# Loading the weights from the output projection on in pairs of tiles

## The chip, the cores and the metric

The program runs on the 8 cores of one Trainium2 chip, each with its own copy of the inputs in memory. The metric is the device time of the slowest core, in microseconds; lower is better. Each core has TensorE (matrix products), VectorE, ScalarE, GpSimd and SyncE (which here only issues transfers), and 16 DMA engines that move data between memory and the core.

## The reference

One layer of an encoder on 512 tokens of width 2048, all in float32: RMS norm, forgetting attention (4 heads of 256, causal, with a learned decay), residual, RMS norm, SwiGLU of width 5632, residual, RMS norm.

```python
h = _rmsnorm(x, norm_mix)
proj = h @ w_in                                   # q, k, v and one forget logit per head
logits = q @ k.T / sqrt(d) + cum[t] - cum[s]      # s <= t
y = _merge_heads(softmax(logits) @ v) @ w_out
x = x + y
h = _rmsnorm(x, norm_ffn)
g, u = h @ w_gate, h @ w_up
x = x + (silu(g) * u) @ w_down
out = _rmsnorm(x, final_norm)
```

## The kernel before

Every core computes 64 of the 512 tokens and needs all weights for them. The weights are cut into 164 tiles of 128 partitions by 2048 float32 (1 MB, 8 KB to a partition), laid out in memory in the order of their use: tiles 0 to 7 are for q, 8 to 15 for k, 16 to 23 for v, 24 to 31 for the output projection, 32 to 119 for gate and up, 120 to 163 for down. A tile holds two units of work for TensorE. `raw` is a store of 20 slots of one tile each, through which all weights go once; four more loads of a tile's size, "xT", bring the transposed input of all tokens through the same slots.

The attention is computed without keys and values of the other tokens being made: queries are multiplied with the k weights, the result is scored against the transposed input, and the probabilities weigh the input, which then goes through the v weights. `turn_x` turns the transposed input back (from then on its slot is free), `weigh` (L896) makes the weighed input and `value` (L905) multiplies it with a unit of v weights. `project`, `gate_up` and `down` all use `products` (L677), which works on one unit: four products of 128x512, of two column halves of the array side by side. The results of the halves are folded together by `fold_rows` (L683).

The order of the loads is written out by `loads()` (L56). `placed()` (L85) plans at build time which slot each load gets: the first 20 loads fill the slots, and each later one takes the slot whose present holder is free first by the estimate `freed_at` (L73). SyncE issues all loads, in this order, on one queue. Ahead of each it waits for two things: that the earlier holder of the slot has been used (`until_used`, on `unit_used`, which TensorE counts up by one with each unit, or on `x_back` for a transposed-x load), and that the load three places before it has landed (`WINDOW`), so that no more than three are under way:

```python
if BEFORE[load] is not None:
    until_used(BEFORE[load])
if at >= WINDOW:
    landed = LOADS[at - WINDOW]
    sp.wait_ge(slot_in[SLOT[landed]], 16 * LANDINGS[landed])
```

The last tile is loaded in two halves. TensorE waits ahead of each unit for its tile's landing (`landed`, L665). `block_of` (L179) finds a unit's columns in `raw`.

Of the kernel before, what the change touches and what calls it, by code (L numbers as in the profile page):

```python
# [26 lines left out]
UNIT = TILE // 2  # L27
Q0 = 0
K0 = Q0 + 2 * D * A // (P * TILE)
V0 = K0 + 2 * D * A // (P * TILE)  # L30
O0 = V0 + 2 * D * A // (P * TILE)
# [5 lines left out]
TILES = UNITS // 2  # L37

SLOTS = 20
# [5 lines left out]


WINDOW = 3

JOBS = [(kind, pair, c) for pair in range(2) for kind, c in [("q", 0)] + [("k", c) for c in range(CHUNKS)]]
JOB_TILES = {job: [job[1] * CHUNKS + n for n in range(CHUNKS)] if job[0] == "q" else [K0 // 2 + 2 * job[2] + job[1]]
             for job in JOBS}


def loads():  # L56


    order = []
    for job in JOBS:  # L60
        order += [("w", n) for n in JOB_TILES[job]]
        if job[:2] == ("k", 0):
            order.append(("xT", job[2]))
    return order + [("w", n) for n in range(V0 // 2, TILES)]


LOADS = loads()

RANK = {load: rank for rank, load in enumerate(load for load in LOADS if load[0] == "w")}
UNITS_OF = [2 * sum(len(JOB_TILES[job]) for job in JOBS[:r + 1]) for r in range(len(JOBS))]  # L70


def freed_at(load):  # L73

    kind, n = load
    if kind == "xT":
        return 88 + 11 * n
    if n < V0 // 2:
        return 10 + 3.5 * RANK[load]
    if n < O0 // 2:  # L80
        return 85 + 5.8 * (n - V0 // 2 + 1)
    return 133 + 1.8 * (n - O0 // 2)


def placed():  # L85

    slot, before, landings, held = {}, {}, {}, []
    for load in LOADS:
        if len(held) < SLOTS:
            slot[load], before[load], landings[load] = len(held), None, 1  # L90
            held.append(load)
        else:
            out = min(held, key=freed_at)
            slot[load], before[load], landings[load] = slot[out], out, landings[out] + 1
            held[slot[out]] = load
    return slot, before, landings


SLOT, BEFORE, LANDINGS = placed()


def fox_layer(nc, x_by_quarter, x_turned, x_own, cols, masks, weights, out):
    with ExitStack() as ctx:
        def sb(name, shape, dt=F32):
            return ctx.enter_context(nc.sbuf_tensor(name, shape, dt))

        def sem(name):
            return ctx.enter_context(nc.semaphore(name))

        raw = sb("raw", [P, SLOTS, TILE])  # L110
# [48 lines left out]
        def flat(ap):  # L159
            return ap.rearrange("p a b -> p (a b)")  # L160
# [17 lines left out]

        def block_of(u, b, width):  # L179

            first = u % 2 * UNIT + b * width
            return raw[:, SLOT["w", u // 2], first:first + width]

        def quarter(t, c):
            return t[:, c * 256:(c + 1) * 256].rearrange("p (k t) -> p k t", t=TOK)
# [28 lines left out]
        slot_in = [sem(f"slot_in{i}") for i in range(SLOTS)]  # L214
        last_in = sem("last_in")
        unit_used = sem("unit_used")
# [26 lines left out]
        @block.sync  # L243
        def _(sp):
            def until_used(load):
                kind, n = load
                if kind == "w":
                    sp.wait_ge(unit_used, 2 * RANK[load] + 2)
                else:
                    sp.wait_ge(x_back, PER_CHUNK * (n + 1))  # L250

            sp.dma_start(cols_sb[:], cols).then_inc(cols_in, 16)
            sp.dma_start(flat(res[:, :, :]), x_own).then_inc(own_in, 16)
            for at, load in enumerate(LOADS):
                kind, n = load
                if load == ("w", PER_CHUNK):
                    sp.dma_start(masks_sb[:], masks).then_inc(masks_in, 16)
                if BEFORE[load] is not None:
                    until_used(BEFORE[load])

                if at >= WINDOW:
                    landed = LOADS[at - WINDOW]
                    sp.wait_ge(slot_in[SLOT[landed]], 16 * LANDINGS[landed])
                slot = SLOT[load]
                if kind == "xT":
                    sp.dma_start(raw[:, slot, :], x_turned[n]).then_inc(slot_in[slot], 16)
                elif n < TILES - 1:
                    sp.dma_start(raw[:, slot, :], weights[n]).then_inc(slot_in[slot], 16)
                else:
                    for part, landed in ((slice(0, UNIT), slot_in[slot]), (slice(UNIT, TILE), last_in)):  # L270
                        sp.dma_start(raw[:, slot, part], weights[n][:, part]).then_inc(landed, 16)
            for c in range(0, CHUNKS, 2):
                sp.wait_ge(scaled, c + 1)
                sp.dma_start(out[:, c * 256:(c + 1) * 256], wide[:, c * 256:(c + 1) * 256]).then_inc(out_done, 16)
            sp.wait_ge(out_done, 16 * CHUNKS)
# [388 lines left out]
        def _(pe):  # L664
            def landed(u):  # L665

                load = ("w", u // 2)
                if u == UNITS - 1:
                    pe.wait_ge(last_in, 16)
                else:  # L670
                    pe.wait_ge(slot_in[SLOT[load]], 16 * LANDINGS[load])

            def products(bank, stat, first, u, start, stop):

                landed(u)
                for b in range(2):
                    ins = nc.tensor.matmul(ps[half(b), bank, :], stat[:, first + b, :], block_of(u, b, BANK),  # L677
                                           start=start, stop=stop, skip_group_check=True)
                ins.then_inc(unit_used, 1)
# [76 lines left out]
            def keys(r):  # L756

                _, pair, c = JOBS[r]
                pe.wait_ge(q_ready, pair + 1)
                bank, u = job_bank(r), K0 + 2 * (2 * c + pair)  # L760
                landed(u)
                for e in range(2):
                    for b in range(2):
                        ins = nc.tensor.matmul(ps[half(b), bank, :], e_stat[:, 4 * pair + 2 * b + e, :],  # L764
                                               block_of(u + b, e, BANK), start=e == 0, stop=e == 1,
                                               skip_group_check=True)
                    ins.then_inc(unit_used, 1)

            def turn_k(r):
                _, pair, c = JOBS[r]  # L770
                pe.wait_ge(rows_taken, r + 1)

                if r >= 2:
                    kind, pair_before, _ = JOBS[r - 2]
                    if kind == "q":
                        pe.wait_ge(q_ready, pair_before + 1)
                    else:
                        pe.wait_ge(k_ready, r - 2 - pair_before)
                for n in range(PER_CHUNK):
                    ins = nc.tensor.transpose(ps[:, FOLD[r % 2], n * P:(n + 1) * P], rows[:, r % 2, n * P:(n + 1) * P],  # L780
                                              ident[:])
                ins.then_inc(rows_turned, 1)
# [117 lines left out]
            def value(k):  # L900

                pe.wait_ge(ph_ready, k + 1)
                landed(V0 + k)
                for h in range(H):
                    ins = nc.tensor.matmul(ps[half(h % 2), O_ROWS[h // 2], 0:HD], ph[:, k % 4, h * TOK:(h + 1) * TOK],  # L905
                                           block_of(V0 + k, h, HD), start=k == 0, stop=k == ND - 1,
                                           skip_group_check=True)
                ins.then_inc(unit_used, 1)
# [155 lines left out]
```

## Time and profile before

| | |
|---|---|
| time, median of 3 runs | 543.47 us (543.0 to 544.6) |
| time of the profiled execution | 545.17 us |
| its span, slowest core (core 1) | 543.0 us |
| spans of the 8 cores | 539.4 to 543.0 us |
| TensorE products, busy | 441.0 us (81%) |
| ScalarE, VectorE, GpSimd, busy | 66.1, 44.6, 12.9 us |
| read from memory, per core | 177.14 MB |
| mean rate over the span | 328 GB/s |

The span is the time from a core's first to its last instruction; the device time of the execution holds 2.2 us more. Busy shares are means over stages that have different limits, so the table is only a frame; what sets the time is read from the stages. In the rows below, L677 and the like are line numbers of the kernel; an engine's name with a q (SPq is SyncE's) is its queue of instructions.

### The profile page before, as it was taken

The page shows a single profiled execution, that of the slowest core. Times are in us where ns is not written, and L with a number is a line of the kernel's source. Part 1 is how long each engine was busy: PE and PEld are TensorE (multiplying, and loading weights), DVE is VectorE, ACT ScalarE, POOL GpSimd, SP SyncE. Part 2 cuts the span into 40 slices and gives each one's busy share as a digit, 9 for nine tenths or more (in the row PEclk, how much of TensorE's full clock was granted, in tenths as well). Part 3 has the DMA queues.
Part 4 walks back from the last instruction along what each step waited for, and adds up shares of the span by engine and source line. Part 5 has one row for each costly group of instructions (what it writes and reads, how often), then busy time and mean ns, then how long its engine had stood idle before and what let it go on. Part 6 is the DMA issues. An engine that isn't in the chain of part 4 may idle for free.

```text
span 543.0 us, 5076 instructions; the slowest of 8 cores (539.4 to 543.0 us)
## 1 busy us (share of the span) xinstructions
PE 441.0 (81%) x2100; PEld 189.7 (35%) x2100; DVE 44.6 (8%) x86; ACT 66.1 (12%) x127; POOL 12.9 (2%) x30
## 2 busy tenths in 40 slices
PE   4999999999999999999776676776765766766855
PEld 4333435777744344344222222222221121221312
DVE  0044212221010000000000000000000000000001
ACT  2043212311111201101001000000010000000001
POOL 4000000000001000000000000000000000000000
PEclk9999999999999999999999999999999999999998
DMA  7999999999999999999999999999999999999992
GB/s 229 326 341 345 333 340 340 333 339 336 319 331 339 340 342 343 342 320 343 336 344 343 341 339 331 330 345 341 340 343 331 338 333 337 340 339 346 337 308 89
DMA packets 25366, 177.99 MB, mean 328 GB/s; under 512 B 2944, under 2 KB 3456, under 8 KB 3968
## 3 DMA queue, kind: packets, MB, share of 16 engines
q1 hardware_dynamic: 25056, 177.41, 97.1%
q8 instruction: 17, 0.28, 0.2%
q10 hardware_dynamic: 288, 0.26, 0.1%
q14 instruction: 5, 0.04, 0.0%
HBM read 177.14 MB, written 0.52 MB: 327 GB/s over the span
## 4 chain that ended last, share of the span: by engine, by line
DMA 50%; PE 46%; ACT 1%; DVE 1%; issue 1%; SPq 0%; DVEq 0%
DMA raw<-weights 50%; PE ps L677 21%; PE ps L801 5%; PE ps L896 5%; PE ps L683 3%; PE ps L764 3%; PE ps L905 3%; PE ps L689 2%; PE ps L876 1%; DMA res<-x_own 1%; PE ps L780 1%; PE ps L792 1%; PE ps L709 1%; DVE xb L534 0%; ACT rows L364 0%
## 5 line engine op out<-in xcount | busy, mean ns | idle before, releaser
L677 PE MATMUL ps<-raw,h 128*64 128x512 f32 x768 | 181.0, 607 | 40.5 <-DMA raw<-weights 38.8
L677 PE MATMUL ps<-raw,aT 128*64 128x512 f32 x352 | 86.7, 614 | 43.6 <-DMA raw<-weights 43.5
L677 PEld LDWEIGHTS ps<-raw,h 128*64 128x64 f32 x768 | 51.0, 138 | 147.9 <-issue 77.4
L677 PEld LDWEIGHTS ps<-raw,aT 128*64 128x64 f32 x352 | 23.0, 138 | 102.0 <-DMA raw<-weights 51.4
L683 PEld LDWEIGHTS ps<-fold,rows 128*128 128x128 f32 x248 | 30.1, 191 | 25.7 <-issue 23.2
L460 ACT ACTIVATE rows<-ps,root 128x512 f32<-128x512 f32 x22 | 15.1, 687 | 176.0 <-PE ps L677 176.0
L683 PE MATMUL ps<-fold,rows 128*128 128x64 f32 x248 | 34.2, 281 | 0.8 <-ACT rows L361 0.8
L896 PE MATMUL ps<-h,xb 128*128 128x256 f32 x128 | 29.5, 384 | 0.8 <-DVE h L611 0.8
L801 PE MATMUL ps<-raw,qk 128*128 128x512 f32 x64 | 29.9, 605 | 0.0
L896 PEld LDWEIGHTS ps<-h,xb 128*128 128x128 f32 x128 | 23.7, 190 | 6.3 <-issue 3.3
L648 DVE TENSOR_TENSOR aT<-ps,wide 128x256 f32<-128x256 f32 x11 | 4.7, 425 | 218.9 <-PE ps L683 218.9
L801 PEld LDWEIGHTS ps<-raw,qk 128*128 128x128 f32 x64 | 11.3, 189 | 17.0 <-issue 16.2
L689 PE MATMUL ps<-ones,squares_ring 128*128 128x1 f32 x64 | 11.1, 301 | 7.4 <-ACT squares_ring L337 7.4
L764 PE MATMUL ps<-raw,e_stat 128*64 128x512 f32 x64 | 15.5, 605 | 0.9 <-ACT e_stat L368 0.9
L905 PE MATMUL ps<-raw,squares_ring 128*64 128x256 f32 x128 | 15.4, 385 | 0.0
L677 PE MATMUL ps<-raw,e_stat 128*64 128x512 f32 x64 | 14.6, 598 | 0.3 <-ACT e_stat L442 0.3
L689 PEld LDWEIGHTS ps<-ones,squares_ring 128*128 128x128 f32 x64 | 10.8, 262 | 9.0 <-issue 9.0
L538 DVE TENSOR_TENSOR res<-ps,res 128x256 f32<-128x256 f32 x7 | 3.0, 425 | 121.0 <-PE ps L683 121.0
L485 ACT ACTIVATE rows<-ps 128x512 f32<-128x512 f32 x3 | 1.8, 597 | 90.4 <-PE ps L677 90.4
L391 ACT ACTIVATE squares_ring<-ps,cols_sb 128x256 f32<-128x256 f32 x16 | 7.6, 474 | 38.8 <-PE ps L896 38.8
L534 DVE COPY xb<-ps 128x512 f32<-128x512 f32 x14 | 9.0, 686 | 33.6 <-PE ps L876 33.6
L350 ACT ACTIVATE squares_ring<-raw 128x512 f32<-128x512 f32 x16 | 9.7, 627 | 10.9 <-DVE seen L553 10.1
(95 smaller groups left out, 148.8 us busy)
## 6 DMA issues: line engine op xcount, KB each, us to landing
raw<-weights SPq DMA_DIRECT2D x163, 1024.0 KB, 9.2
raw<-x_turned SPq DMA_DIRECT2D x4, 1024.0 KB, 9.4
raw<-weights SPq DMA_DIRECT2D x2, 512.0 KB, 9.0
res<-x_own SPq DMA_DIRECT2D x1, 512.0 KB, 5.4
masks_sb<-masks SPq DMA_DIRECT2D x1, 384.0 KB, 10.2
out<-wide SPq DMA_DIRECT2D x2, 128.0 KB, 1.9
out<-wide ACTq DMA_DIRECT2D x2, 128.0 KB, 1.9
cols_sb<-cols SPq DMA_DIRECT2D x1, 58.0 KB, 1.9
```

The lines of the kernel that those rows point to most:

```text
L350: nc.scalar.activation(squared_x[:, k % 2, :], xT_of(k), ACT.Square).then_inc(xT_squared, 1)
L391: nc.scalar.activation(ph[:, k % 4, :], ps[:, PH[k % 4], 0:H * TOK], ACT.Copy, scale=gain_mix[:, k:k + 1]).then_inc(ph_ready, 1)
L460: nc.scalar.activation(rows[:, part, :], ps[:, 2 * (j % 2) + part, :], ACT.Copy, scale=root[:, 1:2]).then_inc(gu_taken, 1)
L534: nc.vector.tensor_copy(xb[:, k % TURNED, :], ps[:, X_BACK[k % 2], :]).then_inc(x_taken, 1)
L677: ins = nc.tensor.matmul(ps[half(b), bank, :], stat[:, first + b, :], block_of(u, b, BANK), start=start, stop=stop, skip_group_check=True)
L683: ins = nc.tensor.matmul(out(n), source[:, n * P:(n + 1) * P], fold[:], start=True, stop=True)
L689: ins = nc.tensor.matmul(ps[:, bank, 0:1], squares_ring[:, k * TOK:(k + 2) * TOK], ones[:, 0:1], start=k == 0, stop=k == ND - 1)
L709: ins = nc.tensor.matmul(ps[first:first + GROUP, GATE, :], gate_w[:, k, :], xT_of(k), start=t == 0, stop=t == HELD - 1, skip_group_check=True)
L764: ins = nc.tensor.matmul(ps[half(b), bank, :], e_stat[:, 4 * pair + 2 * b + e, :], block_of(u + b, e, BANK), start=e == 0, stop=e == 1, sk ...
L801: nc.tensor.matmul(ps[:, SCORE[pair], :], qk[:, k_job % 2, k % PER_CHUNK, :], xT_of(k), start=k == 0, stop=k == ND - 1).then_inc(scored, 1)
L896: ins = nc.tensor.matmul(ps[:, PH[k % 4], 0:H * TOK], xb[:, k % TURNED, j * P:(j + 1) * P], pT[:, j, :], start=j == 0, stop=j == NS - 1)
L905: ins = nc.tensor.matmul(ps[half(h % 2), O_ROWS[h // 2], 0:HD], ph[:, k % 4, h * TOK:(h + 1) * TOK], block_of(V0 + k, h, HD), start=k == 0 ...
```

## The change

From tile 24 on, where the output projection begins, up to tile 161, two neighbouring tiles come in one transfer of 2 MB, with one issue and one landing. Of these pairs two may be under way. Tiles 0 to 23 and the last two still come singly, three at a time. A pair needs two neighbouring slots of which the first has an even number, and `placed()` now chooses the place whose later holder is free first; a pair's `freed_at` is that of its second tile. The queue waits for each earlier holder of either slot. TensorE waits for the landing of the pair. In the bytes of a partition the two tiles stand next to each other in `raw`, while in memory they are 1 MB apart.

```diff
 WINDOW = 3
+PAIR_WINDOW = 2
+
+PAIRED = range(O0 // 2, TILES - 2)
...
-    return order + [("w", n) for n in range(V0 // 2, TILES)]
+    order += [("w", n) for n in range(V0 // 2, O0 // 2)]
+    order += [("two", n) for n in PAIRED[::2]]
+    return order + [("w", n) for n in range(PAIRED.stop, TILES)]
+
+
+def load_of(tile):
+
+    return ("two", tile - (tile - PAIRED.start) % 2) if tile in PAIRED else ("w", tile)
...
-RANK = {load: rank for rank, load in enumerate(load for load in LOADS if load[0] == "w")}
+RANK = {("w", n): rank for rank, n in enumerate([n for job in JOBS for n in JOB_TILES[job]] +
+                                                 list(range(V0 // 2, TILES)))}
...
+    if kind == "two":
+        n += 1
     if n < V0 // 2:
...
-    slot, before, landings, held = {}, {}, {}, []
+
+    slot, before, landings = {}, {}, {}
+    held, count = [None] * SLOTS, [0] * SLOTS
     for load in LOADS:
-        if len(held) < SLOTS:
-            slot[load], before[load], landings[load] = len(held), None, 1
-            held.append(load)
-        else:
-            out = min(held, key=freed_at)
-            slot[load], before[load], landings[load] = slot[out], out, landings[out] + 1
-            held[slot[out]] = load
+        size = 2 if load[0] == "two" else 1
+        first = min(range(0, SLOTS, size), key=lambda s: max(
+            -1 if held[t] is None else freed_at(held[t]) for t in range(s, s + size)))
+        there = [held[t] for t in range(first, first + size) if held[t] is not None]
+        count[first] += 1
+        slot[load], before[load], landings[load] = first, sorted(set(there), key=LOADS.index), count[first]
+        held[first:first + size] = [load] * size
     return slot, before, landings
...
-            first = u % 2 * UNIT + b * width
-            return raw[:, SLOT["w", u // 2], first:first + width]
+            first, load = u % 2 * UNIT + b * width, load_of(u // 2)
+            return raw[:, SLOT[load] + u // 2 - load[1], first:first + width]
...
+                elif kind == "two":
+                    sp.wait_ge(unit_used, 2 * n + 4)
...
-                if BEFORE[load] is not None:
-                    until_used(BEFORE[load])
+                for used in BEFORE[load]:
+                    until_used(used)
 
                 if at >= WINDOW:
-                    landed = LOADS[at - WINDOW]
+                    landed = LOADS[at - (PAIR_WINDOW if kind == "two" else WINDOW)]
                     sp.wait_ge(slot_in[SLOT[landed]], 16 * LANDINGS[landed])
...
+                elif kind == "two":
+                    sp.dma_start(raw[:, slot:slot + 2, :], weights[n:n + 2].rearrange("n p t -> p n t")
+                                 ).then_inc(slot_in[slot], 16)
...
-                load = ("w", u // 2)
+                load = load_of(u // 2)
```

## Rows read from the trace of the kernel before

**Rows 1.** The span in 40 slices, busy tenths of TensorE and the DMA engines.
```profile
PE   4999999999999999999776676776765766766855
DMA  7999999999999999999999999999999999999992
```

**Rows 2.** The chain that ended last: start us, length us, what.
```profile
157.30 3.58 PE ps L677 x16
...
255.63 3.38 PE ps L677 x15
259.01 9.22 DMA raw<-weights
...
529.93 5.38 PE ps L677 x16
```

**Rows 3.** Stretches: us, busy us of PE, PEld, DVE, ACT, POOL; granted clock; DMA share; GB/s.
```profile
60.00:85.00 25.00, 23.83 (x100) 11.64 (x99) 5.02 (x9) 4.79 (x9) 0.00 (x0) 1.00 1.01 343
133.00:180.00 47.00, 46.17 (x276) 26.23 (x276) 5.34 (x11) 7.08 (x16) 3.00 (x5) 1.00 0.99 330
...
142.00:150.00 8.00, 7.42 (x51) 5.18 (x49) 0.48 (x1) 1.42 (x3) 0.00 (x0) 1.00 0.97 308
...
260.00:528.00 268.00, 185.87 (x838) 61.26 (x834) 3.82 (x9) 15.21 (x27) 1.84 (x3) 1.00 1.00 337
```

**Rows 4.** SyncE's waits: total us, times, longest; 85:170, then 260:530 us.
```profile
SPq L263 <- DMA raw<-weights: 70.2, 27, 3.5
SPq L268 <- PE ps L905: 4.4, 4, 1.9
...
SPq L263 <- DMA raw<-weights: 230.0, 85, 3.7
```

**Rows 5.** DMA: one queue's packets, MB, share; issues with KB and us to landing.
```profile
q10 hardware_dynamic: 288, 0.26, 0.1%
...
res<-x_own SPq DMA_DIRECT2D x1, 512.0 KB, 5.4
...
cols_sb<-cols SPq DMA_DIRECT2D x1, 58.0 KB, 1.9
```

**Rows 6.** The same chain, value products of tiles 17, 19, 20, 21, 22 with 23.
```profile
114.67 1.88 PE ps L905 x16
...
127.47 1.88 PE ps L905 x16
...
133.87 1.88 PE ps L905 x16
...
140.27 1.88 PE ps L905 x16
...
145.80 3.63 PE ps L905 x32
```

**Rows 7.** SyncE's issues from tile 4 on, merged, over three windows from 38 us.
```profile
38.69 76.83 SPq L268 DMA_DIRECT2D raw<-weights  x25
...
38.69 83.62 SPq L268 DMA_DIRECT2D raw<-weights  x27
...
38.69 121.27 SPq L268 DMA_DIRECT2D raw<-weights  x39
...
162.77 0.33 SPq L268 DMA_DIRECT2D raw<-weights  x1
```

**Rows 8.** TensorE's products in order of time; in brackets idle time before them.
```profile
414.09 1.94 PE L677 MATMUL ps<-raw,aT 128*64 128x512 f32 x8 [1.08 <-DMA raw<-weights]
...
529.93 5.35 PE L677 MATMUL ps<-raw,aT 128*64 128x512 f32 x16 [1.93 <-DMA raw<-weights]
```

**Rows 9.** Stretches at the end, columns as in the third group.
```profile
527.00:531.00 4.00, 2.07 (x12) 0.60 (x10) 0.00 (x0) 0.00 (x0) 0.00 (x0) 1.00 0.84 280
531.00:534.40 3.40, 3.40 (x11) 0.98 (x8) 0.00 (x0) 0.00 (x0) 0.00 (x0) 0.50 0.07 29
```

## The prediction

> **What bounds the kernel now.** I read the page's first two parts, then the stretches by engine, the chain of waits, and last what the queue on SyncE waits for. The slices of the page show 16 busy DMA engines from the second slice to the last but one, and TensorE at nine tenths until the middle only [rows 1]. The chain splits at 259 us: before it TensorE's products stand end to end, behind it nearly every step is a weight transfer of about 9 us, up to the products that follow the last landing at 529.93 us [rows 2]. So TensorE works off a store of landed tiles until about 259 us and then takes each tile as it comes. But the transfers had been running without a break all the time, so the last landing is set by bytes over rate from the first microsecond on: a microsecond in which the DMA engines have nothing to do, anywhere, comes back at the end, and one that TensorE loses ahead of 259 us does not.
>
> From 260 to 528 us the core moves 337 GB/s with the DMA share at 1.00 [rows 3]. A tile of 1,048,576 bytes at that rate is 3.11 us, a pair 6.22 us. In the same stretch the queue waits 85 times for a landing, and for nothing else [rows 4]: slots never hold it up there. They do hold it up once, between 85 and 170 us: four waits for the value products of L905, 4.4 us together, beside 27 for landings [rows 4]. That is where the kernel is tight; from 142 to 150 us the rate is 308 GB/s and the share 0.97, about 0.7 us of moving lost, (337 − 308) / 337 × 8 [rows 3].
>
> **The change part by part. (1) How much is under way.** Today three tiles are under way when one lands; the queue then sends the fourth with two still moving. With pairs, when one lands the next is sent with the other pair still moving: two tiles again. The cover at the moment of issue is 6.22 us in both, so in a stretch without slot waits the DMA engines go on at 1.00. The first pair is the exception: at its place in the order it is sent when tile 22 has landed, with tile 23 alone moving, 3.1 us of cover. A short transfer takes 1.9 us from issue to landing [rows 5], which is less, so I cost this start at nothing; without the cover it would be those 1.9 us.
>
> **(2) Slots.** A pair is sent when its first tile would have been sent before, so its second tile needs its slot 3.1 us earlier. And the planner now gives out slots by neighbours. Until now tiles 32 to 43 took, in turn, slots of used value tiles and of the four transposed-x loads, which were free long before (32 took x 0's, 35 x 1's, 38 x 2's, 41 x 3's). Now pair 32 takes the slots of tiles 16 and 17, pair 34 those of 18 and 19, pair 36 those of x 0 and 20, then 38 of x 1 and 21, 40 of x 2 and 22, 42 of x 3 and 23. The free x slots no longer stand between, so tile 19's slot is wanted two tiles sooner.
>
> The value products give the times at which slots come free: each row of 16 is one tile, so tile 17 is done at 114.67 + 1.88 = 116.55, 19 at 129.35, 20 at 135.75, 21 at 142.15, 22 at about 147.6 (half of the row of 32), 23 at 149.43 [rows 6]. The queue's issues give the landings, as each tile is sent when the third before it lands. The row of 25 issues from 38.69 us ends with that of tile 32, at 38.69 + 76.83 − 0.33 = 115.19, and that of 27 with tile 34's, at 121.98; tile 31 landed then [rows 7]. Now with pairs. Pair 32 may go at 115.2 but waits for tile 17 until 116.55: pair 30 is still moving until 121.98, so this is free, and pair 32 lands at 121.98 + 6.22 = 128.20. Pair 34 may go at 121.98 but waits for tile 19 until 129.35. Pair 32 has landed 1.15 us earlier: **the DMA engines stand empty**. What a restart costs beyond the bytes no row shows for a large transfer. The lower end is nothing. The upper is the 512 KB load at the start, 5.4 us to landing [rows 5], less its own 524,288 bytes at 337 GB/s, 1.56: 3.9 us. I take the smallest load, 1.9 us [rows 5] less 0.2 for its own bytes: 1.7, as it is hardly anything but the start, while the 512 KB one shares its landing with three tiles sent behind it.
>
> Pair 34 then lands at 129.35 + 1.7 + 6.22 = 137.27. Pair 36 goes at 135.75 (tile 20), its bytes start at 137.45, just behind: lands 143.67. Pair 38: 142.15 + 1.7 = 143.85, lands 150.07. Pair 40: sent about 147.6, ready at 149.3, ahead of time: 156.29. Pair 42 goes at 150.07 and lands at 162.51. Behind it the slots of pairs 24 to 30 are next; they were used in the projection, which runs at two tiles in 3.6 us [rows 2], so the queue waits for landings again. Before, tile 43 landed when tile 46 was sent: the row of 39 issues ends at 38.69 + 121.27 − 0.33 = 159.63 [rows 7]. So the stream is **2.9 us late** from here to the end; a restart at 0 makes it 1.2 (pair 42 at 160.81), at 3.9 it is 5.1 (164.71). TensorE does not feel this until its store is used up. Nobody else is queued behind the waiting SyncE but its own transfers.
>
> **(3) Fewer transfers.** 138 tiles in 69 pairs: 69 issues and 69 completions fewer. An issue is 0.33 us on SyncE [rows 7], beside transfers of 3 us: nothing; an engine that is busy at 1.00 does not wait for it, and if an issue came late two tiles of cover would hide it. A completion is a small packet on each of the 16 engines, between the data. The nearest row is ScalarE's queue, 288 packets in 0.1% of 16 engines' span [rows 5]: 0.1% × 16 × 543 / 288 = 0.03 us each, so 69 of them on each engine are 2.1 us. Those are mostly rows of 1 KB of the output; a completion carries a few bytes. Ends 0 and 2.1; I take **0.4 us saved**, near the low end.
>
> **(4) Rate of a larger transfer.** The share is already 1.00 between 1 MB transfers, so nothing stands idle that a larger one could fill; I take 337 GB/s unchanged. The trace has no transfer of 2 MB. Its stretches run from 330 to 343 GB/s [rows 3] and bound it on both sides. The Trainium skill (DMA: Bandwidth & Descriptors, section Bandwidth) has larger transfers come nearer to the peak; the same page (section Latency and other measured facts) warns of rows a large power of two apart, and a pair lets each partition read two rows 1 MB apart. The first would take time off, the second add it; both stand among the rivals.
>
> **(5) TensorE and the tail.** A pair's first tile becomes usable 3.1 us later. In the landing-bound half TensorE is idle about 1.1 us ahead of each tile of 1.94 us [rows 8]; with pairs it works 3.9 us and idles some 2.3 us. No loss: DMA hides it. The last two tiles still come singly, the last in halves: pair 160 is landed 6.2 us ahead of the end, its 3.9 us of products are done before tile 162 has been there 1 us, and the end after the last bytes is as before. Here the profiled run has something of its own: 527 to 531 us TensorE is half idle, then the granted clock is 0.50, the lower level of 1.2 GHz, until 534.4 [rows 9], and the last 16 products take 5.35 us instead of twice 1.94 [rows 8]: 1.5 us. Ends: 0 and those 1.5 us; I take 0, as the last four tiles now follow each other almost without a gap.
>
> **Sum.** +2.9 − 0.4 = +2.5 us. The profiled execution took 545.17 us (span 543.0, 2.2 around it), which gives 547.7 with its slow tail; the median, 543.47, is 1.7 lower, close to the 1.5 of that tail. Without it: 543.47 + 2.5 = **546.0 us**, by the bounds (+1.2 − 2.1, +5.1 − 0) 542.6 to 548.6. No change means within 0.3%, 541.8 to 545.1.
>
> **The rivals.**
> - *Larger transfers move faster* (chance 0.15, the other side). If pairs run at the 343 GB/s of the 60 to 85 us stretch [rows 3], the 138 tiles take 421.9 us instead of 429.4: −7.5 + 2.9 − 0.4 = −5.0, 538.5 us. It decides from about 340.3 GB/s, where 4.2 us are won and the total is −1.7. For it: 343 was reached. Against it: that stretch had 1 MB transfers too, at the same share. By the Trainium skill's rule on size (same section) this would come true; no run here shows it yet.
> - *The restart is nearly free* (0.17): the stream is 1.2 us late and 0.4 saved: +0.8, 544.3 us, no measurable change. For it: all cores run dry together, and a queue that starts again may find memory idle.
> - *The bursts cost the clock* (0.15). Idle gaps of 2.3 us instead of 1.1 let the granted clock fall to 0.50 oftener, as it did behind idle time at 531 us. In mid-stretch a pair at the lower level, 2 × 3.9 = 7.8 us, would be over 6.22; but the drop at 531 us cost only 1.5 and full clock came back while the products ran: 3.9 + 1.5 is under 6.22, so the transfers still hide it. On the tail of the slowest of eight cores it adds 1.5: 547.5 us.
> - *Rows 1 MB apart slow the memory* (0.05). At 330 GB/s [rows 3] the pairs take 438.5 us, +9.1 + 2.5: 555 us. No row of this trace shows such an access. By the Trainium skill's warning this direction would come.
> - The forecast has 0.48.
>
> Slower than 545.1: most of the forecast (0.38), the clock and the spacing, 0.58. Faster 0.15. Same: the free restart and the low end of the forecast, 0.27. The range 542.6 to 549.0 leaves out the fast and the very slow rival. The forecast's own: 544.3 to 548.6.
>
> **What would show it.** Right: SyncE waits for L905 for longer than 4.4 us, longest about 7 (121.98 to 129.35) less what a landing covers; a stretch 128 to 131 us with the rate far below 337 GB/s; 337 again from 165 us on; the last data 2 to 3 us later. Step 4 is wrong if the rate from 260 to 520 us is off by over 2 GB/s. Step 5 is wrong if TensorE's clock in the pairs' stretch is well under 1.00 and the last products stretch over 4 us. The prediction fails if the transfers never run dry near 129 us, or if the rate moves.

## The result and the profile after

The changed kernel takes 552.31 us in the median of 4 runs (551.53 to 553.48) against 544.04 us: 1.0132 of the time before (95% interval 1.0107 to 1.0156), 7.2 us slower; the two medians themselves lie 8.3 us apart. The forecast was 546.0 us and a range from 542.6 to 549.0. The sign was right, the size was about three times the 2.5 us forecast, and the range did not hold it.

The profiled execution took 551.97 us; its slowest core is core 4, with a span of 550.2 us. The first two parts of its page, over the same 40 slices as [rows 1] (PEclk is the granted clock in tenths):

```profile
PE   4999999999999999996878887787777568775675
...
PEclk9999999999999999999888889879988998989998
DMA  8999999995999999999999999999999999999991
GB/s 237 339 343 336 335 345 311 335 319 186 284 339 352 345 338 348 341 317 343 345 340 349 346 336 320 341 338 346 346 345 334 325 342 334 341 338 332 341 343 61
```

Before, the DMA line was at nine tenths from the second slice to the last but one. Now there is one hole, in the tenth slice (about 124 to 138 us), where the rate is 186 GB/s; the eleventh has 284. From the twelfth on the rates are those of before. New is also the clock line in the second half. The stretches of core 4 (columns as in [rows 3]; the last three numbers are granted clock, DMA share and GB/s):

```profile
100.00:116.00 16.00, 15.11 (x87) 12.33 (x85) 3.19 (x8) 3.77 (x10) 0.00 (x0) 1.00 0.98 321
116.00:122.00 6.00, 6.00 (x39) 4.56 (x37) 1.11 (x2) 0.68 (x2) 0.00 (x0) 1.00 0.94 300
122.00:128.00 6.00, 6.00 (x39) 4.55 (x38) 1.29 (x2) 0.74 (x2) 0.00 (x0) 1.00 0.81 261
128.00:134.00 6.00, 6.00 (x40) 4.65 (x39) 1.29 (x2) 0.95 (x2) 0.00 (x0) 1.00 0.11 22
134.00:140.00 6.00, 6.00 (x40) 4.60 (x39) 1.29 (x2) 0.95 (x2) 0.00 (x0) 1.00 0.86 343
140.00:146.00 6.00, 6.00 (x40) 4.60 (x39) 1.29 (x2) 0.80 (x2) 0.00 (x0) 1.00 0.99 279
...
160.00:260.00 100.00, 94.88 (x484) 39.27 (x480) 3.13 (x8) 13.33 (x24) 2.40 (x5) 1.00 1.00 340
260.00:520.00 260.00, 193.96 (x816) 69.10 (x816) 4.25 (x10) 15.21 (x27) 1.84 (x3) 0.91 1.00 339
```

From 128 to 134 us no more than 22 GB/s move. From 160 us on the rate is 340 and 339 GB/s in transfers of 2 MB, against 337 in transfers of 1 MB [rows 3]: the size of a transfer changed nothing there. What SyncE waits for from 85 to 170 us, to be read beside [rows 4]:

```profile
SPq L280 <- DMA raw<-weights: 40.6, 8, 6.9
SPq L280 <- PE ps L925: 38.7, 5, 12.4
```

L925 is the value product (L905 before). SyncE waits for it 38.7 us instead of 4.4, in five waits, the longest 12.4 us. This is not what the change costs, as for much of that time another pair is still moving. The chain and SyncE's issues show which (value products of tiles 19, 20 and 21, then issues):

```profile
129.03 1.88 PE ps L925 x16
...
135.43 1.88 PE ps L925 x16
...
141.83 1.88 PE ps L925 x16
```

```profile
130.99 13.17 SPq L285 DMA_DIRECT2D raw<-weights  x3
...
154.74 0.37 SPq L285 DMA_DIRECT2D raw<-weights  x1
```

Pair 34 goes at 130.99, right behind the last use of tile 19 at 129.03 + 1.88 = 130.91; pair 36 behind tile 20's (137.31) and pair 38, the last of the three, at 130.99 + 13.17 − 0.37 = 143.79, behind tile 21's (143.71). (TensorE runs 1.6 us later on this core than in [rows 6].) Pair 42 goes at 154.74, when pair 38 has landed. So these are the waits and the pairs that the prediction named. Its chain had 20.7 us from the issue of pair 34 to that of pair 42 (129.35 to 150.07); here it took 23.75. TensorE's lateness on core 4 is not the reason. On core 7 TensorE keeps the times of [rows 6], and tile 19 is used at 127.38 + 1.88 = 129.26 us (forecast 129.35). Core 7's products of tile 19, SyncE's issues of pairs 34 to 38, and that of pair 42:

```profile
127.38 1.88 PE ps L925 x16
...
129.33 13.17 SPq L285 DMA_DIRECT2D raw<-weights  x3
...
153.56 0.37 SPq L285 DMA_DIRECT2D raw<-weights  x1
```

Pair 34 goes at 129.33 and pair 38 at 129.33 + 13.17 − 0.37 = 142.13, both within 0.1 us of the forecast. But pair 42, which waits for pair 38's landing, goes at 153.56 and not at 150.07. So the times at which slots come free were forecast rightly, and 3.5 us were missing in what the transfers take: pair 38 lands 11.4 us after its issue, not 7.9.

Over all eight cores the rates show where the bytes were lost. The mean over cores of 116 to 160 us is 331 GB/s before and 297 after, at 338 GB/s a loss of 44 × 34 / 338 = 4.4 us; of 85 to 116 us it is 335 and 310 (24.2 apart before rounding), 2.2 us. From 260 to 520 us both are 338 to 339. Together 6.6 us late.

Last, the end of core 4, to be read beside [rows 8]:

```profile
527.49 3.65 PE L697 MATMUL ps<-raw,aT 128*64 128x512 f32 x16 [0.98 <-DMA raw<-weights]
...
533.74 8.78 PE L697 MATMUL ps<-raw,aT 128*64 128x512 f32 x32 [2.59 <-DMA raw<-weights]
```

Sixteen products take 3.65 us ahead of the last group, the last 32 take 8.78 us instead of about 7.3: behind an idle time of 2.59 us the clock was at its lower level for some of them (mean granted clock 0.79 from 533 to 541 us).

### The profile page after: what moved, and what is told of

Read it like the earlier page. It is cut to its first block, busy times and chain, and to the rows that moved or that the text cites. A ratio compares the mean times of both kernels' runs of the same rounds, so it can differ in the third digit from the quotient of the medians.

```text
span 550.2 us, 4938 instructions; the slowest of 8 cores (545.7 to 550.2 us)
## 1 busy us (share of the span) xinstructions
PE 456.3 (83%) x2100; PEld 199.0 (36%) x2100; DVE 44.6 (8%) x86; ACT 66.1 (12%) x127; POOL 12.9 (2%) x30
## 4 chain that ended last, share of the span: by engine, by line
DMA 59%; PE 38%; ACT 1%; DVE 1%; issue 0%; SPq 0%; DVEq 0%
DMA raw<-weights 58%; PE ps L697 13%; PE ps L916 5%; PE ps L821 5%; PE ps L784 3%; PE ps L925 3%; PE ps L709 2%; PE ps L703 2%; PE ps L896 1%; DMA res<-x_own 1%; PE ps L800 1%; PE ps L812 1%; PE ps L729 1%; DVE xb L554 0%; ACT rows L384 0%
## 5 line engine op out<-in xcount | busy, mean ns | idle before, releaser
L697 PE MATMUL ps<-raw,h 128*64 128x512 f32 x768 | 189.1, 636 | 37.6 <-DMA raw<-weights 37.6
L697 PE MATMUL ps<-raw,aT 128*64 128x512 f32 x352 | 90.7, 660 | 38.8 <-DMA raw<-weights 38.8
L697 PEld LDWEIGHTS ps<-raw,h 128*64 128x64 f32 x768 | 54.3, 143 | 145.0 <-issue 125.9
L697 PEld LDWEIGHTS ps<-raw,aT 128*64 128x64 f32 x352 | 26.3, 149 | 96.3 <-issue 61.9
L703 PEld LDWEIGHTS ps<-fold,rows 128*128 128x128 f32 x248 | 32.3, 203 | 30.8 <-issue 28.3
L703 PE MATMUL ps<-fold,rows 128*128 128x64 f32 x248 | 36.5, 293 | 0.8 <-ACT rows L381 0.8
L784 PE MATMUL ps<-raw,e_stat 128*64 128x512 f32 x64 | 17.2, 662 | 0.9 <-ACT e_stat L388 0.9
L925 PE MATMUL ps<-raw,squares_ring 128*64 128x256 f32 x128 | 15.4, 385 | 0.0
L697 PE MATMUL ps<-raw,e_stat 128*64 128x512 f32 x64 | 14.6, 599 | 0.3 <-ACT e_stat L462 0.3
```

What stands on the lines that cost most here:

```text
L703: ins = nc.tensor.matmul(out(n), source[:, n * P:(n + 1) * P], fold[:], start=True, stop=True)
```

## The experiments

Theory A is that the queue of transfers runs dry, or thin, because of the waits for slots ahead of 160 us; B that transfers of 2 MB move more slowly; C that the pairs' bursts cost TensorE's clock at the end. Ratios are against the kernel before, run on the same chip; a thousandth is 0.54 us.

**Pairs from tile 64 on.**

```diff
-PAIRED = range(O0 // 2, TILES - 2)
+PAIRED = range(64, TILES - 2)
...
-    order += [("w", n) for n in range(V0 // 2, O0 // 2)]
+    order += [("w", n) for n in range(V0 // 2, PAIRED.start)]
```

> Pairs begin at tile 64 instead of 24, behind the attention, where slots have long been free; the rest of the change stays, with 49 pairs instead of 69. Theory A (the loss lies in waits for slots between 115 and 150 us, and in the start of the first pair): no wait for value products beyond the 4.4 us of before, the start of the first pair costs about 1 us, the slower clock at the end 1 to 2: 545 to 547 us. Theory B (2 MB transfers move more slowly than 1 MB ones, wherever they stand): 49/69 of the loss stays, about 550 us. Theory C (the bursts' clock at the end is most of the loss): 550 to 552 us.

Measured 1.0019 (1.0002 to 1.0037), about 1 us over before: theory A. 49 of the 69 pairs are still there, and nearly all of the loss is gone. What SyncE waits for from 85 to 170 us is that of before again:

```profile
SPq L280 <- DMA raw<-weights: 71.5, 27, 3.5
SPq L288 <- PE ps L925: 2.9, 4, 1.4
```

**All pairs, better slots.**

```diff
+FIRST = {("w", 0): 0, ("xT", 0): 1, ("w", 1): 2, ("xT", 1): 3, ("w", 2): 4, ("xT", 2): 5, ("w", 3): 6, ("w", 8): 7,
+         ("w", 10): 8, ("xT", 3): 9, ("w", 12): 10, ("w", 14): 11}
...
+        first = FIRST.get(load, first)
         there = [held[t] for t in range(first, first + size) if held[t] is not None]
```

> All 69 pairs stay, but the first 20 loads are given slots by hand so that each later pair takes two neighbours that come free at about the same time and early enough (x 0 with tile 16, x 1 with 17, x 2 with 18, 19 with 20, x 3 with 21, 22 with 23). Each pair then waits at most about 2 us for a slot, while another pair moves. Theory A: the DMA share stays near 1.00 from 100 to 160 us and the time falls to 545 to 548 us (the start of the first pair and the clock at the end stay). Theories B and C: 551 to 553 us, as the changed kernel.

Measured 1.0040 (1.0019 to 1.0061), 2.2 us over before: theory A. The hole is gone: from 116 to 160 us the cores move 330 GB/s in the mean, against 297 with the change's slots. On the slowest core (core 3) what remains low is 85 to 116 us, where the first pair starts:

```profile
85.00:116.00 31.00, 29.86 (x154) 20.16 (x153) 8.57 (x17) 9.15 (x20) 0.00 (x0) 1.00 0.97 304
116.00:160.00 44.00, 43.17 (x260) 28.81 (x259) 6.49 (x11) 7.25 (x16) 0.61 (x1) 1.00 1.00 336
```

The waits for the value product (L930 in this kernel) are not gone. SyncE's list on core 3 has none, but on the other seven cores it has 17.9 to 24.6 us of them between 85 and 170 us, none over 7.9 us. On core 0:

```profile
SPq L285 <- PE ps L930: 20.7, 3, 7.9
```

So the length of these waits does not tell what they cost. Here another pair was moving meanwhile, and the engines' share stayed at 0.97 or more (mean over cores) in every stretch of 6 to 8 us from 116 to 160 us.

**Each pair as two transfers of 1 MB**, with the pair's slots, waits and window; landings are counted in tiles.

```diff
-                    sp.dma_start(raw[:, slot:slot + 2, :], weights[n:n + 2].rearrange("n p t -> p n t")
-                                 ).then_inc(slot_in[slot], 16)
+                    for i in range(2):
+                        sp.dma_start(raw[:, slot + i, :], weights[n + i]).then_inc(slot_in[slot], 16)
```

> The pairs' slots, waits and window stay, but each pair is issued as two transfers of 1 MB that count on the same semaphore. Theory A with the waits alone as the cost: unchanged, 551 to 553 us. If a good part of the loss is that a 2 MB transfer takes longer from its issue to its first bytes on an empty queue (about 2.5 us in the changed kernel against the 1.7 predicted), the three restarts each save about 1 us: 549 us. Theory B (large transfers are slow): 545 us.

Measured 1.0133 (1.0114 to 1.0152): the whole loss, without a single transfer of 2 MB. Theory B is out, and so is the idea that a large transfer starts later than a small one.

**The slots alone**: the kernel before, single transfers, three under way, with the slots that the change gives out.

```diff
+    singles = [load for load in LOADS if load[0] == "xT" or load[1] < O0 // 2]
+    pairs = [[("w", n), ("w", n + 1)] for n in range(O0 // 2, TILES, 2)]
+    for group in [[load] for load in singles] + pairs:
+        size = len(group)
+        first = min(range(0, SLOTS, size), key=lambda s: max(
+            -1 if held[t] is None else freed_at(held[t]) for t in range(s, s + size)))
+        for s, load in enumerate(group, first):
+            slot[load], before[load] = s, held[s]
```

> The kernel before, single transfers of 1 MB and three under way, with the slots that the change gives to the two tiles of each pair; each tile waits only for the holder of its own slot. Theory A: tile 35 now waits for tile 19 until about 129 us with two tiles under way since about 122, so the queue runs dry for 2 to 4 us: 546 to 548 us, less than the pairs lose, as the wait is for one slot and not two. Theories B and C: 544 us, as before.

Measured 1.0138 (1.0121 to 1.0155). Theory A names the cause, but the size was missed again: 7.5 us, where I had expected 2 to 4 and less than with pairs. SyncE's waits on the slowest core (core 5; L907 is the value product), and stretches of 1 us:

```profile
SPq L270 <- PE ps L907: 21.7, 5, 6.0
```

```profile
131.00:132.00 1.00, 1.00 (x9) 0.56 (x6) 0.00 (x0) 0.00 (x0) 0.00 (x0) 1.00 0.00 0
132.00:133.00 1.00, 1.00 (x6) 0.88 (x5) 0.00 (x0) 0.00 (x0) 0.00 (x0) 1.00 0.00 0
133.00:134.00 1.00, 1.00 (x6) 0.89 (x5) 0.00 (x0) 0.47 (x1) 0.00 (x0) 1.00 0.51 90
...
138.00:139.00 1.00, 1.00 (x6) 0.87 (x6) 0.00 (x0) 0.00 (x0) 0.00 (x0) 1.00 0.00 0
139.00:140.00 1.00, 1.00 (x6) 0.90 (x5) 0.00 (x0) 0.17 (x1) 0.00 (x0) 1.00 0.00 0
```

The queue runs dry a second time around 138 us. Tile 36 waits at the head of the queue for tile 20's slot, and tile 37 behind it, whose slot (x 0's) had long been free, can't go: one late slot holds up all that stand behind it. In the mean over cores this kernel moves 331 GB/s from 85 to 116 us and 281 from 116 to 160, so nearly all of its loss, 6.4 of 6.8 us, lies behind 116 us.

**What thin cover costs**: the kernel before with two transfers under way, and with one.

```diff
-WINDOW = 3
+WINDOW = 2
```

> The kernel before, with two single transfers under way instead of three, so that each is sent with one tile of 3.1 us still moving: the cover that the first pair had. By the prediction's price (a restart of 1.7 us) one tile covers it and the time stays at 544 to 546 us. If a start takes about 2.5 us and the 16 engines do not finish together, the DMA share falls below 1.00 throughout and the time grows by 5 to 15%: 570 to 625 us.

Measured 1.119 (1.1136 to 1.1245), some 65 us over 168 loads: 0.39 us for each that is sent with one tile of 3.1 us still moving. Between 260 and 520 us (the same columns) the share is 0.92 and the rate 300 GB/s, so the engines neither stay full nor move as fast:

```profile
260.00:520.00 260.00, 175.33 (x722) 59.07 (x720) 3.40 (x8) 15.33 (x27) 0.61 (x1) 0.93 0.92 300
```

```diff
-WINDOW = 3
+WINDOW = 1
```

> The kernel before with one transfer under way: each of the 168 is sent on an empty queue, so the time from one issue to the next is the price of a restart and 1 MB, measured by itself. By the prediction's 1.7 us: 1.7 + 3.1 = 4.8 us each, 820 us in all. By what the changed kernel shows between an issue on an empty queue and the first bytes, 2.5 us: at least 5.6 us each, 950 us or more (less what 1 MB gains when it moves faster than 337 GB/s).

One run of 870.6 us, between the two expectations and nearer to the first: (870.6 − 544) / 168 = 1.9 us more for each load. Its issues (KB each, us to landing):

```profile
raw<-weights SPq DMA_DIRECT2D x163, 1024.0 KB, 4.9
```

4.9 us less 3.11 for the bytes is 1.8: the price of 1.7 that the prediction took for a start on an empty queue held. (The first bytes come later than that, for pair 34 on core 4 over 2 us after its issue at 130.99, but they then move faster than 337 GB/s; the rows are in the last section.)

**A covered start of the first pair**, once with the changed kernel's own slots and once with the better ones. The edit is the same:

```diff
-                    landed = LOADS[at - (PAIR_WINDOW if kind == "two" else WINDOW)]
+                    landed = LOADS[at - (PAIR_WINDOW if kind == "two" and n > PAIRED.start else WINDOW)]
```

> The changed kernel with its own slots; only the first pair is sent when the third load before it has landed, with two tiles still moving. If what is lost at the start of the first pair adds to what the slot waits cost, this wins about 2 us: 549 to 551 us, 1.009 of before. If the slot waits alone set the landings behind 130 us (pair 34 goes when tile 19 is used, whenever the stream came there), what is saved at 93 us is waited for at 129, and the time is that of the changed kernel, 1.013.

With the change's slots: 1.0156 (1.0125 to 1.0188), nothing won. The mean rate from 85 to 116 us rises from 310 to 331 GB/s, and that from 116 to 160 us falls from 297 to 282: 1.9 us won, 2.0 lost. These are the rates of the slots alone (331 and 281), so with a covered start the pairs lose what their slots lose. The second expectation holds: tile 19 is used when it is used, and whoever comes early waits longer.

> The kernel with the better slots (1.0040 of before), and the first pair sent when the third load before it has landed, as a single tile would be, so that it starts with two tiles still moving and not one. Theory A (the queue running thin is the whole loss ahead of 160 us): the 85 to 116 us stretch goes back from about 309 to about 336 GB/s, worth 2 us, and the time is 544.5 to 546 us against about 544.5 to 545.5 of before; what is left is the clock at the end. If the start of the first pair was not the cause: 547 to 548 us.

With the better slots: 1.0050 (1.0019 to 1.0082) against 1.0040 without, not told apart. The start is mended here too (333 GB/s from 85 to 116 us, against 315 in the mean over cores), and part of it is given back: 321 GB/s from 116 to 160 us against 330. All eight cores still have 20.0 to 26.2 us of waits for the value product here, and whoever comes early can wait longer there too; that this is where the gain goes is not shown. The time did not follow the expectation.

**Single tiles at the end**, added to the kernel with better slots and the covered start:

```diff
-PAIRED = range(O0 // 2, TILES - 2)
+PAIRED = range(O0 // 2, TILES - 14)
```

> As the kernel with better slots and a covered first pair, but the last 14 tiles come singly, three under way, instead of the last two. Theory C (TensorE's longer idle gaps between pairs let the granted clock fall on the last products of the slowest core): 1 to 2 us less than the kernel that has pairs to the end, equal to before within 0.2%. If the clock does not matter there: the two are equal.

Measured 1.0011 (0.9988 to 1.0033), 2 us below the one with pairs to the end; the intervals still overlap. The profiles are plainer. Over the 8 us that hold the last products (527 to 535), the granted clock of 6 of 8 cores lies between 0.68 and 0.91 with pairs to the end, and that of all 8 is 1.00 with single tiles at the end. The slowest core's rows, of the kernel with pairs to the end (core 7, stretch) and of this one (core 2, products):

```profile
527.00:535.00 8.00, 6.55 (x21) 1.98 (x23) 0.00 (x0) 0.00 (x0) 0.00 (x0) 0.68 0.58 229
```

```profile
527.36 1.94 PE L702 MATMUL ps<-raw,aT 128*64 128x512 f32 x8 [1.52 <-DMA raw<-weights]
530.79 3.65 PE L702 MATMUL ps<-raw,aT 128*64 128x512 f32 x16 [1.50 <-DMA raw<-weights]
```

**Four single transfers under way** in the kernel before (`WINDOW = 4`).

> The kernel before, with four single transfers under way instead of three: more bytes under way without pairs. If more bytes under way move faster: 540 us or less. If the engines are full at three (share 1.00): 543 to 546 us, as before.

Measured 0.9986 (0.9966 to 1.0005): no change that can be told. With transfers of 1 MB, more than three under way bring nothing.

## Why the prediction was wrong

- **(1) The first pair's start, costed at nothing: wrong as a price, without effect in the sum.** It lost 2.2 us of moving from 85 to 116 us. The tile of cover was no full 3.1 us: on core 4 pair 24 goes at 93.28 us and tile 23 has landed at 95.59. With a covered start those 2.2 us were given back in the longer wait at tile 19, and nothing was won. Where no such wait follows, the start is paid: pairs from tile 64 on lose about 1.4 us of moving from 195 to 235 us (330 GB/s in the mean over cores against 342).
- **(2) Slots: the mechanism was right, and this is the term that was mis-sized.** It was +2.9 us, between 1.2 and 5.1, and measured 6.6 together with the first point. Slots alone, without pairs, make all of the loss; pairs whose slots come free in time make little of it. The waits stood where the step had them (the rows of core 7), but the landings behind them came later than it added up. Of the step's two assumptions the restart of 1.7 us held (1.8), and the rival of a nearly free one falls. The other did not: "its bytes start at 137.45, just behind", and the same for the pairs behind it, took a transfer to cost nothing beyond its bytes as soon as it is ready before the last bytes of the one ahead. The runs with one and two transfers under way put a price on that: 1.9 us with no cover, and still 0.39 us with a whole tile of it. In the step's own chain pairs 36, 38 and 40 go with 1.5, 1.5 and 2.5 us still moving, less than a tile, and each start is costed at nothing. An estimate from these: 1.15 dry and 1.9 for pair 34, and something like 1 us for each of the three that follow, makes 6 us. It is argued and not shown pair by pair: on core 7 pair 40 goes at 147.66 with pair 38 moving until 153.56, so its start was covered, and part of the loss fell while the engines were hardly idle (last paragraph of this section). The upper bound took the highest restart and left this out, so it was no bound.
- **(3) Fewer completions, −0.4 us: not seen.** Two transfers in place of each pair's one gave 1.0133 against 1.0132; a saving of 0.4 us is less than these intervals can tell.
- **(4) Rate unchanged: right.** The two rivals on the rate, faster and slower, fall: from 260 to 520 us the cores move 338 GB/s in the mean after, and 339 before. The Trainium skill's rule that larger transfers come nearer to the peak (DMA: Bandwidth & Descriptors, section Bandwidth) did not show between 1 and 2 MB, since with three of 1 MB under way the engines were at 1.00 already; its warning about rows a large power of two apart did not show in pairs of rows 1 MB apart.
- **(5) The end, costed at nothing: too low.** The rival of the clock was real: with pairs the mean clock of a core from 260 to 520 us is 0.87 to 0.93 instead of 0.98 to 1.00, and 4 of 8 cores have it under 0.95 in the 8 us of the last products, against 1 before. In mid-stretch this is hidden, as foreseen; on the slowest core it adds about 1.5 us (8.78 against 7.3), and single tiles at the end win about 2, in intervals that overlap. Here the prediction argued with the last four tiles following each other almost without a gap; but it is the gap ahead of them, 2.59 us, behind which the clock is found low on core 4. Such a gap does not always do it: on core 1 the same 32 products follow 2.76 us of idle time and take 7.09 us, at a granted clock of 1.00.

The two terms that were missed, 6.6 us in place of 2.9 and about 1.5 in place of 0, come to 8.1 us, beside 7.2 by the ratio and 8.3 by the medians.

Left open: from 140 to 146 us core 4 moves 279 GB/s with its engines at 0.99, well below 337. It is so on all cores: 292 GB/s in the mean at a share of 0.97, where the kernel before has 330 at 1.00. No experiment took this apart.

## What to carry to other kernels

Where transfers set the time, read how much is still moving at each moment of issue, not only whether the next one is ready in time: between a full queue and a dry one there is a stretch in which the engines already idle, and with one tile of cover it was paid at every issue, 0.39 us each. A planner that groups buffers should be costed by the time at which the later of each group comes free, in the order of the queue; the check is the list of what the queue waits for, read beside the rate in the same stretch, ahead of any thought about transfer size: waits of 20 us cost next to nothing while another pair moved, and waits of 39 us left a hole. And a saving upstream of a wait for a slot can be no saving, as here the covered start.

## What the runs showed of the hardware

After a dry stretch a core moves more than in the steady state:

```profile
132.00:133.00 1.00, 1.00 (x6) 0.87 (x5) 0.00 (x0) 0.13 (x1) 0.00 (x0) 1.00 0.00 0
133.00:134.00 1.00, 1.00 (x7) 0.87 (x6) 0.00 (x0) 0.34 (x1) 0.00 (x0) 1.00 0.64 131
134.00:135.00 1.00, 1.00 (x9) 0.90 (x8) 0.00 (x0) 0.40 (x1) 0.00 (x0) 1.00 0.99 401
```

At about the same share of busy engines, 401 GB/s here (core 4 of the changed kernel) against 337 [rows 3]. So in the steady state the 16 engines are busy but not at their own limit. The Trainium skill (HBM Reference, section Specifications (TRN2)) has two cores share the bandwidth of one memory, and one alone go well above its share. 401 would fit this if the neighbour was dry at that moment. That is not shown: from 134 to 135 us of their own spans cores 5 and 0 move 451 and 418 GB/s, and the traces show neither which cores share a memory nor how the starts of their spans lie to each other. In either case a busy share near 1.00 on the DMA engines is no proof that more could not be moved: in this kernel it went with 279 GB/s (140 to 146 us on core 4) and with 401.
